# Ten low splits of FFN weights on GpSimd in a two-layer decoder trunk

### What does this kernel compute?

```
for i in range(2):                     # layer 0: dilated attention, layer 1: spatial gating
    mix = mixer(x @ w_in)              # 12 heads or 12 groups, beside 4-head memory attention
    y = concat(mix, memory) @ w_out[i]
    x = layer_norm(DN_ALPHA * x + y)
    f = (silu(x @ w_gate[i]) * (x @ w_up[i])) @ w_down[i]      # 1024 -> 2816 -> 1024
    x = layer_norm(DN_ALPHA * x + f)
```

### What was edited?

Of ten units, the third of four of g tiles 1, 2 and 3 and of u tiles 1 and 2 in each layer, GpSimd makes the low half and VectorE passes over it. GpSimd counts them in a semaphore of its own, and whoever waited for the count of low halves now waits for both counts. The tables stay, also those by which raw buffers are given out. On GpSimd the first five stand between the broadcasts of the first and second norms' gains, the other five ahead of the last.

```diff
--- before.py
+++ after.py
@@ -254,6 +254,8 @@
 
 
 HIGHS, LOWS = spread(HIGHS_AT), spread(LOWS_AT)
+ON_POOL = {UNIT_OF[kind, L, n, 2] for kind in "gu" for L in range(2) for n in range(1, 4) if (kind, n) != ("u", 3)}
+POOL_UNITS = sorted(ON_POOL)
 _split_at = {u: i for i, units in enumerate(LOWS) for u in units}
 HALF = 2
 _free = [HALF * (STEP_AT[after] + 1) if after else 0 for _, n, after, _ in ROOMS for _ in range(n)]
@@ -428,6 +430,12 @@
 
 
 
+    def wait_split(engine, u):
+
+        engine.wait_ge(sem("unit_low"), u + 1 - sum(v <= u for v in ON_POOL))
+        if POOL_UNITS[0] <= u:
+            engine.wait_ge(sem("unit_low_pool"), sum(v <= u for v in ON_POOL))
+
     def landed(u):
         return sem(f"raw_landed{RAW_SLOT[u]}"), 16 * sum(RAW_SLOT[v] == RAW_SLOT[u] for v in range(u + 1))
 
@@ -451,11 +459,11 @@
     def room_left(engine, name):
 
         if last_in(name) >= 0:
-            engine.wait_ge(sem("unit_low"), last_in(name) + 1)
+            wait_split(engine, last_in(name))
 
     def load_unit(sp, u):
         if RAW_BEFORE[u] is not None:
-            sp.wait_ge(sem("unit_low"), RAW_BEFORE[u] + 1)
+            wait_split(sp, RAW_BEFORE[u])
         else:
             wait_for_room(sp, *ROOMS[ROOM_OF[RAW_SLOT[u]]][0:3:2])
         name = UNITS[u]
@@ -482,13 +490,20 @@
         high, _ = split_into(u)
         nc.scalar.activation(high, raws[RAW_SLOT[u]][:, :], ACT.Copy).then_inc(sem("unit_high"), 1)
 
+    def split_pool(pool, u):
+        pool.wait_ge(sem("unit_high"), u + 1)
+        high, low = split_into(u)
+        nc.gpsimd.tensor_tensor(low, raws[RAW_SLOT[u]][:, :], high.bitcast(F32), ALU.subtract).then_inc(sem("unit_low_pool"), 1)
+
     def split_dve(dve, u):
+        if u in ON_POOL:
+            return
         dve.wait_ge(sem("unit_high"), u + 1)
         high, low = split_into(u)
         nc.vector.tensor_tensor(low, raws[RAW_SLOT[u]][:, :], high.bitcast(F32), ALU.subtract).then_inc(sem("unit_low"), 1)
 
     def unit_ready(pe, u):
-        pe.wait_ge(sem("unit_low"), u + 1)
+        wait_split(pe, u)
 
     def unit_free(u):
 
@@ -588,7 +603,7 @@
             ins = nc.vector.tensor_copy(mK[:, g[2], :], group_bank(g, M))
         elif g[0] == "k":
             if g == ("k", 0, 0):
-                dve.wait_ge(sem("unit_low"), LAST_EARLY + 1)
+                wait_split(dve, LAST_EARLY)
             if g[1] >= 4:
                 dve.wait_ge(sem("scores"), TEAM_AT[g[1] - 4] + 1)
             ins = nc.vector.tensor_copy(K[g[1] % 4][:, 4 * g[2]:4 * g[2] + 4, :], group_bank(g).rearrange("p (c t) -> p c t", t=P))
@@ -1181,11 +1196,15 @@
     @block.gpsimd
     def _(pool):
 
-        for i in range(2):
-            spread_rows(pool, f"gains_landed{i}", f"gains_spread{i}", gb)
+        spread_rows(pool, "gains_landed0", "gains_spread0", gb)
+        for u in POOL_UNITS[:5]:
+            split_pool(pool, u)
+        spread_rows(pool, "gains_landed1", "gains_spread1", gb)
         spread_rows(pool, "sgu_gains_landed", "sgu_gains_spread", sgb)
         inverse_root_v(pool)
         spread_rows(pool, "gains_landed2", "gains_spread2", gb)
+        for u in POOL_UNITS[5:]:
+            split_pool(pool, u)
         spread_rows(pool, "gains_landed3", "gains_spread3", gb)
 
     PE_STEPS = {"qturn": qturn_pe, "S": S_pe, "T": T_pe, "A": A_pe, "R": R_pe, "wo": wo_pe, "xturn": xturn_pe, "g": g_pe,
```

### What did one profiled run look like?

How to read it: one execution, slowest core, us unless ns; L and a number is a source line. 1 busy time by engine, 2 the same in 40 slices (tenths; PEclk the granted TensorE clock), 3 DMA queues, 4 the chain that set the end, 5 groups by cost and what they waited for, 6 DMA issues and landing times.

```text
span 464.9 us, 7053 instructions; the slowest of 8 cores (461.5 to 464.9 us)
## 1 busy us (share of the span) xinstructions
PE 444.7 (96%) x2820; PEld 365.5 (79%) x2820; DVE 320.7 (69%) x406; ACT 261.6 (56%) x339; POOL 17.9 (4%) x16
## 2 busy tenths in 40 slices
PE   5999999999999999799999999998999999999993
PEld 2999887778888877588878888887777688878882
DVE  3647525330222127778989999899989899899876
ACT  4655622221140016576698787759967587876851
POOL 0000000000000000200000200020203000200000
PEclk9899999999999999999999999999999999999998
DMA  7997733320104015999999999999999999999901
GB/s 214 330 327 227 264 106 141 117 92 1 47 29 153 0 47 158 309 342 338 325 311 342 346 307 330 348 344 304 338 342 342 295 339 345 344 303 350 331 22 45
DMA packets 31012, 111.52 MB, mean 240 GB/s; under 512 B 3578, under 2 KB 3834, under 8 KB 30980
## 3 DMA queue, kind: packets, MB, share of 16 engines
q1 hardware_dynamic: 29672, 107.77, 69.9%
q10 hardware_dynamic: 1308, 3.31, 2.2%
HBM read 110.54 MB, written 0.52 MB: 239 GB/s over the span
## 4 chain that ended last, share of the span: by engine, by line
PE 87%; DVE 8%; DMA 2%; issue 1%; ACT 1%; SPq 0%; DVEq 0%; ACTq 0%
PE ps L506 27%; PE ps L508 26%; PE ps L507 26%; DVE low L488 4%; PE ps L735 2%; DMA raw<-w 2%; PE ps L782 1%; PE ps L692 1%; PE ps L1022 1%; DVE st L932 1%; DVE X L944 1%; DVE t_norm L937 1%; DVE r L929 1%; PE ps L1112 1%; PE ps L684 0%
## 5 line engine op out<-in xcount | busy, mean ns | idle before, releaser
L488 DVE TENSOR_TENSOR low<-raw,high 128x1024 fp32r<-128x1024 f32 x190 | 227.1, 1248 | 23.3 <-ACT high L483 23.3
L483 ACT ACTIVATE high<-raw 128x1024 fp32r<-128x1024 f32 x190 | 190.6, 1055 | 23.6 <-PE ps L508 12.3
L506 PE MATMUL ps<-high,rTh 128*128 128x512 f32 (+1 forms) x208 | 81.9, 394 | 2.4 <-DVE rTl L950 2.4
L508 PE MATMUL ps<-high,rTl 128*128 128x512 f32 (+1 forms) x208 | 80.3, 386 | 0.0
L507 PE MATMUL ps<-low,rTh 128*128 128x512 f32 (+1 forms) x208 | 80.2, 385 | 0.0
L506 PE MATMUL ps<-high,xTh 128*128 128x512 f32 (+1 forms) x144 | 50.9, 353 | 3.6 <-DVE low L488 3.6
L507 PE MATMUL ps<-low,xTh 128*128 128x512 f32 (+1 forms) x144 | 50.0, 347 | 0.0
L508 PE MATMUL ps<-high,xTl 128*128 128x512 f32 (+1 forms) x144 | 50.0, 347 | 0.0
L506 PEld LDWEIGHTS ps<-high,rTh 128*128 128x128 f32 x208 | 39.1, 188 | 10.7 <-DVE rTl L950 3.0
L508 PEld LDWEIGHTS ps<-high,rTl 128*128 128x128 f32 x208 | 39.1, 188 | 8.1
L507 PEld LDWEIGHTS ps<-low,rTh 128*128 128x128 f32 x208 | 39.1, 188 | 7.4
(11 more groups left out here) (117 smaller groups left out, 553.4 us busy)
## 6 DMA issues: line engine op xcount, KB each, us to landing
raw<-w SPq DMA_DIRECT2D x190, 512.0 KB, 18.2
raw<-xT SPq DMA_DIRECT2D x8, 512.0 KB, 12.3
B<-bias ACTq DMA_DIRECT2D x6, 512.0 KB, 4.0
raw<-memT SPq DMA_DIRECT2D x4, 512.0 KB, 11.4
wsT<-wsT SPq DMA_DIRECT2D x1, 768.0 KB, 17.1
X<-x SPq DMA_DIRECT2D x1, 512.0 KB, 5.7
out<-X SPq DMA_DIRECT2D x2, 256.0 KB, 2.0
ident<-ident ACTq DMA_DIRECT2D x1, 64.0 KB, 7.3
```

The costliest lines, as they stand in the source:

```text
L483: nc.scalar.activation(high, raws[RAW_SLOT[u]][:, :], ACT.Copy).then_inc(sem("unit_high"), 1)
L488: nc.vector.tensor_tensor(low, raws[RAW_SLOT[u]][:, :], high.bitcast(F32), ALU.subtract).then_inc(sem("unit_low"), 1)
L506: nc.tensor.matmul(dst, xh, wh, start=first, stop=False)
L508: return nc.tensor.matmul(dst, xl, wh, start=False, stop=last)
```

### How long did it take before?

| | us |
|---|---|
| median of 3 runs | 468.79 (465.69 to 477.09) |
| the profiled execution's own time | 466.75 |
| its span, slowest core | 464.9 |
| TensorE busy | 444.7 (96%) |
| VectorE busy | 320.7 (69%) |
| ScalarE busy | 261.6 (56%) |
| GpSimd busy | 17.9 (4%) |

### What was predicted before the run?

The prediction took TensorE to set the pace in the FFN stages, with VectorE nearly as full. It summed 468.8 - 0.4 + about 1 = 469.4 us and predicted 469.3 us, range 465.5 to 474.5.

### What happened to the run time?

The edit cost 1.3% of the run time.

The changed kernel took 1.0133 times as long as the one before (95% interval 1.0090 to 1.0176): 6.2 us more on the 468.8 us of before. Its median was 475.17 us; the profiled execution took 475.77 us, with a span of 473.6 us on its slowest core, against 466.75 and 464.9. On some chips of the experiments some cores were granted a TensorE clock of 0.81 to 0.95 of full speed; there single FFN stages are read on cores above 0.98, or the comparison is called weak.

The account below looks back on a forecast made before the run.

Parts of the forecast that it names:

- TensorE sets the pace, so relieving VectorE gives back about 0.4 us: Second layer's FFN: TensorE waited for a low split once, so faster low halves can give back about 0.4 us.
- GpSimd work slows VectorE: FFN stages: beside 3.40 us of two broadcasts, four VectorE low splits took 6.25 us, where 4.9 us was expected.
- The price, 0.4 us per us of GpSimd: VectorE beside GpSimd work: 1.3 us lost per 3.4 us of GpSimd, so 0.7 to 3 us per moved split.
- 1.7 to some 3: Time in us of one split on GpSimd: lower bound from two 1024-element broadcasts in 3.40 us, longer for two inputs.
- 2.5 us gained to 9 lost: VectorE's net change for five moved splits per layer, each costing it 0.7 to 3 us and saving 1.2.
- The idle time of about 7 us in a layer takes up most of the loss: VectorE's idle time in a layer absorbs most of its loss, so TensorE loses 0 to 2 us per layer.
- The sum, about 1 us lost: Whole kernel: 468.8 us less 0.4 regained plus about 1 lost gives 469.4 us.

### Why was the prediction wrong?

The main cause: while GpSimd makes a low half, VectorE's own split stands still, and VectorE's list feeds TensorE nearly without spare time in the first tiles of an FFN. On the slowest core VectorE made ten low halves fewer and still spent 236.3 us on them where it had spent 227.1. Each of the 80 GpSimd splits on the 8 cores met a VectorE split that took 3.28 us in the mean in place of 1.22 and ended 1.08 or 1.09 us behind it. The two FFN stages grew by 2.4 and 3.35 us, 5.75 of the kernel's 6.2 us (ratio 1.0133, 1.0090 to 1.0176; 469.3 us with a range up to 474.5 had been forecast, and the median was 475.17). With ten GpSimd subtractions that nobody waits for, and the ten VectorE splits taken out, the kernel was still slower by 0.82% (0.53 to 1.11%), while the taken-out splits alone gave a ratio of 0.9994 and the doubled waits alone 1.0019 (0.9977 to 1.0062).

- *TensorE sets the pace, so relieving VectorE gives back about 0.4 us.* Right, and even that was not found: with the ten low halves made by nobody the time was that of before (0.9968 to 1.0021), 93.35 us for the second FFN against 93.45.
- *GpSimd work slows VectorE.* The mechanism was right: two VectorE splits beside two GpSimd splits took 6.40 us in place of 2.4, and the second ended 1.09 us after GpSimd did, though a split alone takes 1.22. The Trainium skill (SBUF — State Buffer, "SBUF: two separate sides") says that whichever of the two holds the shared port pair blocks the other for its whole instruction; by that rule, the trace agrees.
- *The price, 0.4 us per us of GpSimd.* Mis-sized. It was read beside two broadcasts, each of which stretched one split, to 1.89 and 2.18 us. Beside GpSimd's own splits it was 4.0 us in 5.3 us, 0.75. Over the kernel each GpSimd split took 2.97 us, near the top of the forecast "1.7 to some 3", and cost VectorE 2.15 us on the slowest core (1.9 by the medians of all cores) while it saved 1.23 (1.1): 0.8 to 0.9 us net, up to 4.6 us per layer. The forecast span of 2.5 us gained to 9 lost held that.
- *The idle time of about 7 us in a layer takes up most of the loss.* This is the step that failed. Of at most 4.6 us net, TensorE lost 2.4 and 3.35, where 0 to 2 had been allowed per layer. Idle time summed over a stage is no reserve: most of it is VectorE waiting for TensorE's sums in single places, and VectorE still had 5.5 us of such waits after the change. What counts is the spare time at each hand-over. Before, VectorE's product of the hidden values (hid) in the second FFN's first tile ended at 378.49 us and TensorE turned it at 380.10: 1.61 us to spare. After, that product began 24.50 us behind the first residual sum (r) of the norm ahead where it had been 21.18, so 3.3 us later, and TensorE stood for 1.58 us. That is the first 1.60 us of the loss. In the next two tiles TensorE waited for a stretched low split itself, 0.93 and 1.01 us. In the fourth and later tiles, without GpSimd splits, nothing was lost, and nothing came back either, since TensorE ran those at its 16.8 us before as well.
- *The sum, about 1 us lost.* It was added up too low even by its own terms: 0 to 2 us in each of two layers has its middle at 2 us for the kernel, not at 1. The layers together lost 5.75.
- *Would later tiles have been free?* The prediction did not ask; only in part. With the ten splits in gate tiles 3 to 5 and up tiles 3 and 4, those tiles cost nothing in layer 0 and in the last two tiles of layer 1, but one tile of layer 1 lost 2.3 us. On one core the norm of layer 0 waited 2.40 us for a broadcast behind the splits in GpSimd's list, and ahead of the last norm late broadcasts stretched three splits from 3.49 to 5.28 us. Each stage grew by 1.9 to 3.6 us in all.

Could TensorE have lost time by waiting for GpSimd's later result? The trace of the changed kernel says no: all 60 pauses of TensorE in the two FFN stages, on 8 cores, ended 0.05 to 0.15 us after an instruction of VectorE and at least 1.13 us after GpSimd's last split. Nor did later loads hold VectorE up: its idle time ahead of splits, nearly all of it behind ScalarE's high halves, fell from 23.3 to 19.7 us. The unused subtractions gave 3.8 of the 6.2 us because each costs VectorE less and because of where they fell. They stretched a VectorE split to 2.74 us in the mean, the real ones to 3.28. And in the second FFN's first tile the second unused subtraction began after VectorE had begun its last split ahead of the hidden product, so that tile lost nothing, where it lost 1.60 us in the changed kernel. That is luck of where the instructions fell.

What is open: why the second FFN lost 3.4 us with the unused subtractions added and all VectorE splits kept, no more than with the change, though VectorE then carried more. Also open is where all of the first FFN's 2.4 us went: it was lost in the first three tiles, as in the second, but TensorE's pauses in the profile grew by only about 0.9 us there.

### What carries over to other kernels?

Moving a two-input vector operation from VectorE to GpSimd is not an offload while VectorE runs such operations too: compare the time by which GpSimd stops VectorE (here 1.9 to 2.15 us) with the time the move saves on VectorE (1.1 to 1.23 us), not busy shares. First find out what the relief is worth by leaving the work out; here it was nothing. And read the reserve at each hand-over to the engine that sets the pace, not as idle time summed over a stage.

### What did the runs show of the hardware?

- A GpSimd subtraction of 128x1024 took 2.41 us at the least and 2.97 us in the mean, VectorE's 1.22. The Trainium skill (GPSIMD Engine Reference, "Elementwise — side-by-side cycle accounting") has 4497 ns for a two-input add of 2048 fp32 elements; half of it, 2.25 us as an estimate from that page, is near the fastest one here.
- A VectorE split that met a GpSimd subtraction ended 1.08 or 1.09 us after it, in 80 of 80 cases in the changed kernel and in 80 of 80 with unused subtractions. Alone it takes 1.22 us, so nearly all of it came behind GpSimd's end, however early it had begun.
- The exclusion works both ways. On one core of the run with unused subtractions three of them took 20.31 us, the first alone 14.64, while VectorE ran twelve splits in 13.70 us, 1.14 us each, at full pace:

```profile
241.63 20.31 POOL L498 TENSOR_TENSOR unused<-zeros 128x1024 f32<-128x1024 f32 x3 [12.71 <-ACT high L486]
...
240.81 13.70 DVE L491 TENSOR_TENSOR low<-raw,high 128x1024 fp32r<-128x1024 f32 x12
```

- A GpSimd broadcast that followed another kind of GpSimd instruction began late with no wait shown: 12.69 us in the kernel with later tiles, 14.03 and 12.71 us in the changed kernel, 13.85 us before the change, and 5.8 to 15.4 us over all cores of these runs. The reason was not tried; in the first kernel it was on the path to the norm.
